# Layer 1's own-token experts: the first gathers of two head halves written to even and odd partitions

### What does this kernel compute?

```python
def peer_ffn(h, wq, keys, u, v):
    q = (x @ wq).reshape(ntok, PEER_HEADS, 2, PEER_HALF)
    scores = jnp.einsum('nhpd,hpkd->nhpk', q, keys)
    sub_val, sub_idx = lax.top_k(scores, PEER_TOPK)
    cand = (sub_val[:, :, 0, :, None] + sub_val[:, :, 1, None, :]).reshape(ntok, PEER_HEADS, -1)
    top_val, top_pos = lax.top_k(cand, PEER_TOPK)
    e1 = take(sub_idx[:, :, 0], top_pos // PEER_TOPK)
    e2 = take(sub_idx[:, :, 1], top_pos % PEER_TOPK)
    expert = e1 * PEER_NKEYS + e2
    g = softmax(top_val)
    act = gelu(einsum('nd,nhkd->nhk', x, u[expert]), approximate=False)
    return einsum('nhk,nhkd->nd', g * act, v[expert])
```

### What does the change do?

Part 0 goes to the even partitions and part 1 to the odd ones: the columns of `picks` are written with stride 2, the indices of a half are transposed from columns of stride 2 into 64 partitions of their own (`half_number`, cast to `half_index`), and the gathers of a half write every second partition of the ring. The numbers and the gates of all 128 picks are transposed once, behind the second half (`turn_whole`, `keep_whole`), where each half had its own before.

```diff
-        raised, upper = ph.sb("x_raised", [HP, P]), ph.sb("x_upper", [HP, P], U32)
+        half_number, half_index = ph.sb("x_half_number", [HP, P]), ph.sb("x_half_index", [HP, PARTS, P], U32)
 def slot_of(part):
-    return picks[:, :, part * HP:(part + 1) * HP]
+    return picks[:, :, part::PARTS]
 # GpSimd, for each part
-    q = slice(part * HP, (part + 1) * HP)
     seconds(part)
-    pool.wait_ge(S("kept"), 3 * part + 1)
-    if part:
-        pool.tensor_copy(upper[:], raised[:]).then_inc(S("index_ready"), 1)
-        pool.wait_ge(S("index_ready"), part + 1)
-    else:
-        pool.tensor_copy(index[q], number[q]).then_inc(S("index_ready"), 1)
-        pool.wait_ge(S("index_ready"), 1)
+    pool.wait_ge(S("kept"), part + 1)
+    pool.tensor_copy(half_index[:, part, :], half_number[:]).then_inc(S("index_ready"), 1)
+    pool.wait_ge(S("index_ready"), part + 1)
     for n in range(BUFS):
-        where = (upper if part else index)[0:HP, n:n + 1]
-        pool.indirect_dma_start(ring[q, n, :], None, D["puv"], bass.IndirectOffsetOnAxis(where, 0))...
+        where = bass.IndirectOffsetOnAxis(half_index[:, part, n:n + 1], 0)
+        pool.indirect_dma_start(ring[part::PARTS, n, :], None, D["puv"], where)...
 # TensorE
 def turn(part):
-    rows = (part + 1) * HP
+    pe.transpose(PS[0:HP, 6 + part, 0:P], picks[:, 1, part::PARTS], ident[:]).then_inc(S("turned"), 1)
+
+def turn_whole():
     for i in range(2):
-        mm = pe.transpose(PS[0:rows, 6 + part, i * P:(i + 1) * P], picks[:, 1 + i, 0:rows], ident[:])
-    if part:
-        mm = pe.transpose(PS[0:HP, 6 + part, 2 * P:3 * P], picks[:, 1, HP:P], ident[:])
+        mm = pe.transpose(PS[:, 6, (1 + i) * P:(2 + i) * P], picks[:, 1 + i, :], ident[:])
     mm.then_inc(S("turned"), 1)
 # VectorE, ahead of its loop over the tokens
-    dve.wait_ge(S("kept"), 5)
-    dve.tensor_copy(index[HP:P], number[HP:P]).then_inc(S("rest_ready"), 1)
+    dve.wait_ge(S("kept"), PARTS + 1)
+    dve.tensor_copy(index[:], number[:]).then_inc(S("rest_ready"), 1)
 # ScalarE
 def keep_turned(part):
     act.wait_ge(S("turned"), part + 1)
     if part:
-        act.activation(raised[:], PS[0:HP, 6 + part, 2 * P:3 * P], ACT.Copy).then_inc(S("kept"), 1)
-    act.activation(number[q], PS[q, 6 + part, 0:P], ACT.Copy).then_inc(S("kept"), 1)
-    act.activation(gate[q], PS[q, 6 + part, P:2 * P], ACT.Copy).then_inc(S("kept"), 1)
+        act.wait_ge(S("index_ready"), part)
+    act.activation(half_number[:], PS[0:HP, 6 + part, 0:P], ACT.Copy).then_inc(S("kept"), 1)
+
+def keep_whole():
+    act.wait_ge(S("turned"), PARTS + 1)
+    act.activation(number[:], PS[:, 6, P:2 * P], ACT.Copy).then_inc(S("kept"), 1)
+    act.activation(gate[:], PS[:, 6, 2 * P:3 * P], ACT.Copy).then_inc(S("kept"), 1)
```

More of the change, by code:

```diff
@@ L2245, in _ @@
                 for part in range(PARTS):
-                    q = slice(part * HP, (part + 1) * HP)
                     seconds(part)
-                    pool.wait_ge(S("kept"), 3 * part + 1)
-                    if part:
-                        pool.tensor_copy(upper[:], raised[:]).then_inc(S("index_ready"), 1)
-                        pool.wait_ge(S("index_ready"), part + 1)
-                    else:
-                        pool.tensor_copy(index[q], number[q]).then_inc(S("index_ready"), 1)
-                        pool.wait_ge(S("index_ready"), 1)
+                    pool.wait_ge(S("kept"), part + 1)
+                    pool.tensor_copy(half_index[:, part, :], half_number[:]).then_inc(S("index_ready"), 1)
+                    pool.wait_ge(S("index_ready"), part + 1)
                     for n in range(BUFS):
-                        where = (upper if part else index)[0:HP, n:n + 1]
-                        pool.indirect_dma_start(ring[q, n, :], None, D["puv"], bass.IndirectOffsetOnAxis(where, 0)).then_inc(row_loaded[n], 16)
+                        where = bass.IndirectOffsetOnAxis(half_index[:, part, n:n + 1], 0)
+                        pool.indirect_dma_start(ring[part::PARTS, n, :], None, D["puv"], where).then_inc(row_loaded[n], 16)
                 pool.wait_ge(S("rest_ready"), 1)
@@ L2306, in _ @@
                     turn(part)
+                turn_whole()
                 pe.wait_ge(S("one_ready"), 1)
@@ L2381, in _ @@
                 keep_turned(1)
-                act.wait_ge(S("kept"), 5)
+                keep_whole()
+                act.wait_ge(S("kept"), PARTS + 2)
                 act.wait_ge(S("zeroed"), 1)
```

### Where does the old version spend its time?

How to read it: one execution, slowest core, us unless ns; L and a number is a source line. 1 busy time by engine, 2 the same in 40 slices (tenths; PEclk the granted TensorE clock), 3 DMA queues, 4 the chain that set the end, 5 groups by cost and what they waited for, 6 DMA issues and landing times. The chain is left out here.

```text
span 3202.8 us, 55959 instructions; the slowest of 8 cores (3168.3 to 3202.8 us)
## 1 busy us (share of the span) xinstructions
PE 2780.3 (87%) x22566; PEld 2361.9 (74%) x22566; DVE 1927.2 (60%) x3936; ACT 1044.3 (33%) x1913; POOL 1039.1 (32%) x803
## 2 busy tenths in 40 slices
PE   5997999776899795999999999995997997755997
PEld 3896888763898785888888988893786887542443
DVE  3643555567298894777777777776642555454333
ACT  2333444221343352333333333332333542111111
POOL 1341100123666782333333322325341101015321
PEclk8998999778899897999999999996988998777999
DMA  6631000120454358999999999974740001139997
GB/s 198 242 106 29 3 3 3 57 70 13 147 155 145 128 237 265 297 302 286 306 310 306 304 308 308 309 253 163 260 133 28 3 3 57 70 120 231 338 336 268
DMA packets 178935, 568.30 MB, mean 177 GB/s; under 512 B 16630, under 2 KB 88438, under 8 KB 154360
## 3 DMA queue, kind: packets, MB, share of 16 engines
q1 hardware_dynamic: 128344, 336.12, 32.6%
q0 software_dynamic: 49760, 226.52, 21.0%
q10 hardware_dynamic: 576, 2.10, 0.2%
HBM read 527.94 MB, written 36.73 MB: 176 GB/s over the span
## 5 line engine op out<-in xcount | busy, mean ns | idle before, releaser
L2710 PE MATMUL PS<-hh,uh 128*128 128x384 f32 x768 | 260.1, 339 | 9.0 <-DVE ul L2795 8.9
L2864 POOL DMA_INDIRECT x_ring<-pu,x_index x128 | 164.6, 1286 | 317.6 <-DVE x_dot L2891 298.7
L2721 PE MATMUL PS<-vh,wh 128*128 128x512 f32 x768 | 239.7, 393 | 30.4 <-DVE wl L2822 30.4
L2710 PE MATMUL PS<-hh,ul 128*128 128x384 f32 x768 | 259.6, 338 | 0.0
L2710 PE MATMUL PS<-hl,uh 128*128 128x384 f32 x768 | 259.3, 338 | 0.0
L2802 DVE TENSOR_TENSOR vl<-v,vh 128x1024 fp32r<-128x1024 f32 x128 | 156.8, 1225 | 157.5 <-ACT vh L2747 157.5
L2864 POOL DMA_INDIRECT x_ring<-pv,x_index x128 | 141.4, 1105 | 322.8 <-DVE ffn L2897 271.2
L2721 PE MATMUL PS<-vl,wh 128*128 128x512 f32 x768 | 238.8, 392 | 0.0
L2721 PE MATMUL PS<-vh,wl 128*128 128x512 f32 x768 | 238.6, 392 | 0.0
L2349 DVE CUSTOM_DVE_ANT_0 x_ring<-x_ring,PS 128x1024 f32<-128x1024 f32 x88 | 107.5, 1221 | 165.6 <-DMA x_ring<-puv,x_index 121.0
L601 POOL TENSOR_TENSOR w_lo<-w_raw,w_hi 128x1024 fp32r<-128x1024 f32 (+2 forms) x44 | 132.1, 3002 | 217.1 <-ACT w_hi L672 217.1
(11 more groups left out here) (531 smaller groups left out, 7182.9 us busy)
## 6 DMA issues: line engine op xcount, KB each, us to landing
v<-pv SPq DMA_DIRECT2D x32, 2048.0 KB, 14.8
u<-ut SPq DMA_DIRECT2D x96, 512.0 KB, 13.0
wts<-v SPq DMA_DIRECT2D x12, 2048.0 KB, 7.4
g<-wts SPq DMA_DIRECT2D x32, 768.0 KB, 25.5
rows<-w_mod SPq DMA_DIRECT2D x22, 1024.0 KB, 7.4
w_raw<-w_ch SPq DMA_DIRECT2D x36, 512.0 KB, 5.2
wm<-w_mod SPq DMA_DIRECT2D x18, 1024.0 KB, 8.4
s_raw<-wq SPq DMA_DIRECT2D x32, 512.0 KB, 3.5
```

Source lines behind the costliest of these rows:

```text
L2710: mm = pe.matmul(PS[:, 6 + h % 2, 0:TD], wt[:, h % 2, k, :], x[:, k, 0:TD], start=(n == 0), stop=(n == 3 * KC - 1))
L2721: mm = pe.matmul(PS[:, 2 * o + c, :], wt[:, t % 2, toks], x[:, t % 2, c * 512:(c + 1) * 512], start=(t == 0 and n == 0), stop=(t == P - 1 ...
L2864: pool.indirect_dma_start(W["ring"][:, b, :], None, D["pu" if n < P else "pv"], where).then_inc(W["row_loaded"][b], 16)
```

### How fast was the old version?

| | us |
|---|---|
| median of 3 timed runs | 3382.53 |
| lowest and highest of them | 3214.92, 3412.9 |
| profiled execution, its own time | 3204.95 |
| its span (slowest core, core 5) | 3202.8 |
| spans of the 8 cores | 3168.3 to 3202.8 |
| GpSimd, its first gather of this stage (core 5) | 2880.62 |
| VectorE's last product of a gathered row starts | 3177.5 |

### Faster or slower?

The edit saved 0.52% of the run time.

| | before | with the change |
|---|---|---|
| median of 14 timed runs, us | 3214.84 | 3205.78 |
| profiled execution, us | 3204.95 | 3188.67 |
| its span, slowest core, us | 3202.8 (core 5) | 3185.1 (core 0) |

The ratio is 0.9948, 95% interval 0.9925 to 0.9972, some 17 us less (0.0052 of 3214.84). It leaves out the executions in which the cores of a die ran at a lower granted clock and the time was longer, and the medians hold them, so it is not the quotient of the medians. Its interval stands for a gain of 9 to 24 us; the two profiled executions differ by 16.3 us.

A forecast was written before the change was run, and what follows sets the result against it. Taken as bound by its gathers, DMA engines always busy: 27 us less transfer, 2.5 for a dry queue, some 2 for the neighbour, 22 net; 3205 less 22 is 3183, from the lowest timed run 3193; said 3188, range 3165 to 3395.

The forecast's parts named there:

- every second partition is slower still: Rival for the halves' gathers: at half of 208 GB/s they take 141 us instead of 70.6, time 3275 us; chance 0.05.
- 64 rows in a gather are slow wherever they lie: Rival for the halves' gathers: 208 GB/s comes from 64 rows, not their place; nothing changes, 3205 us; no separate chance.
- a block of neighbouring partitions as such: Halves' gathers: writing 64 neighbouring partitions was held to cause 208 GB/s; spreading them should restore 337 GB/s.
- Compute doesn't meet the gain: Later stream: TensorE needs 2.64 us a token against 3.1 us of transfer, so the whole stream moves forward.
- the queue idles for some 2.5 us. Net 24 us: Between the halves: first half lands in 21.8 us, second indices come at 24.5 us; 27 us of gain becomes 24.
- 27 us less of transfer: Halves' gathers: 14.7 MB take 43.6 us at 337 GB/s instead of 70.6 us at 208 GB/s.
- The dry queue: Gather queue between the halves: it waits for the second half's indices, forecast at some 2.5 us.
- The delay of the second picks, 24.5 us: Before the second half's gathers: its indices come 24.5 us behind the first gather, VectorE's work on the picks, which stays.
- The neighbour's share: Gathers of cores sharing a limit: a core taking more early leaves its neighbour less, a loss of 2 us or so.

### Why was the prediction right, and where a step missed?

**The cause of the gain.** In the kernel before, the first gathers of the stage, 28 of them with 64 rows each, wrote one half of the ring's partitions at a time, 0 to 63 or 64 to 127, at 205 to 213 GB/s, with all 16 DMA engines shown busy. With the change they write every second partition, at 306 to 399 GB/s from 3 to 20 us behind the first gather. With the blocks put back and everything else left as changed, the rate was 205 to 213 GB/s again and the stage's last product came 300.7 us (cores 0 to 3) and 298.4 us (cores 4 to 7) behind the first picks, as before (302.0 and 298.9); with the change it comes at 293.5 and 282.8. That is the main cause of the ratio of 0.9948, and the prediction had it. It also had named two rivals, that every second partition is slower still (half of 208 GB/s) and that 64 rows in a gather are slow wherever they lie: the changed kernel's own trace rules both out.

**Why the place matters.** I had put the low rate down to a block of neighbouring partitions as such. That was half right: with the first half put into the 64 neighbours 32 to 95 it moved at 374 to 401 GB/s. In every layout that ran, what counted was that a gather reaches partitions on both sides of 64.
The Trainium skill, "SBUF — State Buffer", section "Door 1: The DMA port swizzle", says why: a partition's DMA port follows from bits of its number, and the bit worth 64 picks between the two ports of a cluster, so that 0 to 63 and 64 to 127 reach 8 ports each. Worked out by its formula, the even partitions, the odd ones and 32 to 95 reach all 16. Its figure of 27.2 GB/s a port makes an estimate of 218 GB/s for 8 ports and 436 for 16; the traces agree, with 205 to 213 and up to 429 in the windows shown. The same page's section "Can I just issue two DMAs to hit both halves?" holds that only a transfer over all 128 partitions reaches all ports; here it is the measurement that decides, and gathers of 64 rows moved at up to 429 GB/s.

**Compute doesn't meet the gain.** The forecast was that the gathers stay the bound behind the halves, 2.64 us a token for TensorE against 3.1 us of transfer. The DMA share was 0.99 there before and after. That was right, though on core 0 TensorE was the slower one for a while: behind the pause between the halves it was busy for 99.4 of 100 us on buffers already full, and later for 45 of 50, with the DMA share at 0.99 both times.

**The step that missed: "the queue idles for some 2.5 us. Net 24 us".** I forecast 27 us less of transfer, less 2.5 us in which the gather queue runs dry between the halves and 2 us that a core loses because its neighbour moves more, 22 in all. Measured were some 17 us by the ratio (9 to 24), and 8.5 us on cores 0 to 3 and 16.1 on cores 4 to 7 in the stage. That the profiled execution took 3188.67 us where 3188 was said is luck: the 3188 was picked between a sum of 3183 and one of 3193, and the range of 3165 to 3395 held the time of before as well. The dry queue is the term that was too small. The delay of the second picks, 24.5 us, was read from core 5 alone, but cores 0 to 3 had needed 31.5 to 34.5 us in the same trace.

Before the change it hardly mattered: the first half took 35 us to move, so the queue was never dry, and the first product came at 43.4 and 43.5 us on the two groups of cores. With the fast halves the second picks are what the stage waits for: the first product comes at 41.3 us on cores 0 to 3 and 30.8 on cores 4 to 7, a difference of 10.5 us, and the last product keeps 10.7 us of it. In the 40 us from 20 us behind the first gather on, the DMA share was 0.59 to 0.72 on cores 0 to 3, that is 11 to 16 us idle, and 0.86 to 0.97 on cores 4 to 7, 1 to 6 us; before it was 1.01 or 1.02 on all.

The delay is VectorE's, which stands still 10.5 us in this work on cores 0 to 3 and not at all on cores 4 to 7. With some 10 us of VectorE's work for the second picks left out there were no pauses, and the last product of cores 0 to 3 came at 278.4 us instead of 293.5, that of cores 4 to 7 at 278.6 instead of 282.8; some 4 us of both may come from each row being fetched twice in that run.

**An index that comes earlier alone doesn't help.** Issuing the second half right behind the first one, with other tokens' indices that were at hand, gave 0.9946 against 0.9948. The 14 buffers were full sooner and then waited for the gates, the weights that come with the second picks. The ring cannot hold more than 14 tokens before the second picks are there, whatever the order of its filling.

**The neighbour's share was under-sized, 2 us where the rates make it some 6.** While others were in their slow halves, a core moved up to 427 GB/s. From 70 to 100 us behind the first gather, cores 4 to 7 moved 372 GB/s on average before and 339 with the change: 33 GB/s over 30 us is 1.0 MB, some 3 us at 337 GB/s. In the 100 us that follow they moved 339 GB/s before and 333 after, which over 150 us or so is another 2 to 3 us. With 27 less 6 for the neighbour and 1 to 6 us of dry queue, one comes to 15 to 20 us for cores 4 to 7; measured were 16.1. On cores 0 to 3 the rates were 353 and 332 GB/s, then 338 and 334, which makes 3 to 4 us, and 27 less that and 11 to 16 us of dry queue is 7 to 13 us; measured were 8.5. That sum is argued from the rates, no run took this share apart.

**The early start had been worth nothing.** Without early halves, with all 88 gathers of 128 rows and behind the second picks, the last product came at 300.7 and 300.0 us: the kernel before had spent as much on its slow halves as it won by starting 24 us earlier. Only with the full rate does the early start pay, 12.2 us on average.

**Open.** Why VectorE pauses, and why on cores 0 to 3 only. The runs show this much: with no gather in flight the pauses are 0.0 us on all cores; on cores 0 to 3 they are 8.6 us in the kernel before, 10.5 with the change and 28.0 with twice the gathers in flight. No semaphore explains them. The shortened picks had none though gathers were in flight, but that run was on another chip.
The Trainium skill, "Runtime: NRT & Kernel Launch", section "Instruction fetch mechanics", says that a sequencer fetches its instructions through a DMA queue of its own, in blocks of 16 KiB. A fetch held up behind the gathers could stop VectorE like this, and the trace, which records fetches as packets of kind "instruction", speaks against it. This is core 0 with twice the gathers in flight, first from 2872 to 2880 us, then from 2880 to 2900:

```profile
q0 software_dynamic: 501, 3.28, 100.2%
q14 instruction: 1, 0.01, 0.2%
...
q0 software_dynamic: 1134, 7.37, 87.5%
```

In the second stretch, in which pauses of 4.93, 8.20 and 1.65 us ended, no fetch is recorded. So, as far as the trace records fetches, at least the last two are not explained by one, and the cause stays open.

### What carries over to other kernels?

When a transfer covers fewer than 128 partitions, look at its GB/s while the DMA share says 1.0: a low rate with busy engines was here a matter of where it writes. Let a partial transfer reach both sides of partition 64, by a stride of 2 or by a block in the middle. And when a transfer becomes faster, look on every core, not on the slowest alone, for what it used to hide: here the wait for the second picks, which moved the end as soon as the queue could run dry.

### What did the runs show of the hardware that was not expected?

- The DMA share does not tell a slow transfer from a fast one: it was 1.01 to 1.03 at 208 GB/s and 0.99 at 337 GB/s.
- 64 partitions moved as fast as 128: up to 429 GB/s in gathers of 64 rows, up to 423 GB/s in gathers of 128 rows (means of 5 and 17 us).
- Cores moved over 400 GB/s while others were in slow halves, in a pause or not yet gathering; in the long stream, 100 to 200 us behind the first gather, every core of every run stayed at 332 to 347 GB/s.
- VectorE, without any wait, stood still 26 to 30 us on cores 0 to 3 with twice the gathers in flight (9 to 12 with the change), and 0.0 us on cores 4 to 7 with the same program.
